# First tiles split on ScalarE and VectorE, chunk operands reloaded a quarter at a time, the gate's shift behind the first chunk, the last activation by halves

## The chip, the cores and the metric

One Trainium2 chip; the program runs on 8 NeuronCores at once. Each core computes 128 of the 1024 tokens of the result and, for these, everything before them that they need. The metric is the device time of the slowest core, in microseconds (us). PE is TensorE, DVE is VectorE, ACT is ScalarE, POOL is GpSimd, SP is SyncE, which here only issues DMAs.

## The reference

Two blocks of a language model on one sequence of 1024 tokens with 1024 channels, all in float32. The change touches the first block only:

```python
xn = rms_norm(h, pre_mix_g)
p  = xn @ w_in                       # 1536 conv columns, 1824 RWKV columns
gB, gC, hA = split(p[..., :1536])
y_a = gC * causal_dwconv(gB * hA, conv_a_w)
q  = p[..., 1536:]
q  = q + (token_shift(q) - q) * shift_mu
r, k, v, wd, ad, gd = split(q)
g  = sigmoid(gd) @ g2                # 160 gate columns
y  = wkv7(r, decay, k, v, kk, a)     # recurrent state, chunks of 64 tokens, 8 heads
y_b = (head_group_norm(y) + bonus) * g
h  = h + rms_norm(concat(y_a, y_b) @ w_out, post_mix_g)
f  = causal_dwconv(rms_norm(h, pre_ffn_g) @ w_up, ffn_conv_w) + ffn_conv_b
gate, up = split(f)
h  = h + rms_norm((gelu(gate) * up) @ w_down, post_ffn_g)
# then the second block: two attentions, gates, an MLP of 4096, a gated embedding
```

## The kernel before

**Split products.** Activations lie transposed, 128 channels on the partitions and 1024 tokens along them. Weights come in units of 128 x 1024 (512 KB), 120 of them, through two buffers `w_raw`. Each unit is split into a high part `w_hi` and the rest `w_lo` (float32r), each activation tile likewise into `hi` and `lo`, and a product is three matmul pairs: hi by hi, hi by lo, lo by hi (`unit`, L612 to L621). `split` (L581) makes both parts on POOL; for the units in `ACT_HIGHS` ACT makes the high part. The semaphore `w_ready` counts split units, `w_used` used ones. SP loads unit n once `w_ready` has reached n - 1 (L553), so one buffer ahead.

**Start.** SP issues par, cst, the tiles of x with the units 0 and 1 among them, and two tables (L541 to L550). For each of the eight tiles of x ACT makes the square into `sq` and `u1_hi`; DVE adds the square to `sums` and makes `u1_lo` (L1335 to L1338). The next square waits for the addition, since there is one `sq`. POOL splits units 0 and 1. PE runs `first_two` (L646): the units 0 and 1, four k steps of one, four of the other, then by turns, each step waiting for its `u1_lo`. After it comes `sum_squares` (two float32 matmuls with ones), on which the factor `rs` rests (ACT: Ln, Exp) and with it every eviction.

**Units 2 to 26.** PE fills the waits of the RWKV preparation with k steps of the other units. `UNITS_IN1` is 27, so the input stage uses units 0 to 26; `U_OUT1` is 27 as well. The last two units (the 160 gate columns) run by halves of the tokens (`last_two`, L669), and `u1_half_read` tells when the first half of u1 is no longer wanted.

**Reload.** kap, bet and the products w were written to HBM. `reload` (L520) fetches them into the place of u1, in four groups of 256 tokens (`GR` = 4; four chunks each). A group is kap and bet (512 KB each) and two parts of `w_all` (256 KB each), and counts on `chunks_in[g]`. It stands behind the load of unit 28: groups 0 and 1 behind `u1_half_read`, then the wait for unit 26, the conv half `ya_raw`, the wait for the gate's shift (`d_sh.at(14, "mix")`), `g2`, groups 2 and 3, dist, and only then the loads of unit 29 and on.

**Chunk loop.** 16 chunks of 64 tokens. PE turns bet, k and v (`turn_chunk`), forms the pair products, closes the blocks of the inverse (`off_first`, `off_second`), then z, u, the new state s and the output, with `fill` steps of the output product `w_out` (jobs, L831) and of the gate product (L849) between. DVE works its queue in order: for each chunk the copies of z and u (L1563), `masked_pairs` (L1547), the state (L1575, L1578). Ahead of the loop stand `keep_off(0)` (L1502: waits for group 0, multiplies it with a mask), `evicted(14)` (L1354), two `masked_pairs` and `mixed_in(14)` (L1359), the gate's shift. At the head of chunks 1, 5 and 9 stands `keep_off` of group 1, 2, 3, which waits for `chunks_in` of that group. On PE the turn of chunk 0 for s = 1 waits for the eviction of unit 26, `off_first` for `keep_off(0)`. ACT copies the turned chunk (L2131), `f_m` (L2136), then `gate_scaled(1)` (L1975, into `sums`), then `inv_all` (L2142), for which PE waits before z, then `gate_sigmoid(1)`.

**Last tile of the first FFN.** 22 tiles of gate and up columns. DVE evicts, runs three taps of the convolution on each (L1661, L1667), ACT the gelu. In the last tile (L1695) the product with the gelu, `f_hi` (ACT, L2312) and `f_lo` already go by halves of the tokens, behind three taps on the whole width. PE's `last_down` of half b waits for `lo{b}` (L1052).

## Time and profile before

| | |
|---|---|
| runs | 1786.55, 1796.78, 2019.19 us; median 1796.78 |
| profiled execution | 1796.87 us, span of the slowest core (core 5) 1794.8 us, so 2.1 us lie around the span |
| spans of the 8 cores | 1783.8, 1773.6, 1782.6, 1771.5, 1793.4, 1794.8, 1779.3, 1770.7 us |
| busy on core 5 | PE 95%, PE weight load 73%, DVE 58%, ACT 30%, POOL 24% |
| input stage | to 362 us |
| chunk loop | 375 to 557 us |
| first FFN | about 657 to 1391 us |

Busy shares say which engine has work, not what ends last. PE is near its limit over long stretches; the places at which it is idle are read from the rows of the trace, where the bracket behind an instruction gives the idle time before it and what ended it. Instructions that follow each other closely with the same form are merged in a row (xN), so a row's duration spans N of them.

### The profile page before, as it was taken

To read this page: it belongs to the slowest core of one execution; us is meant where nothing else is said; L and a number is where in the kernel's file an instruction comes from. 1 tells how busy PE (TensorE), PEld (TensorE's weight loads), DVE (VectorE), ACT (ScalarE), POOL (GpSimd) and SP (SyncE) were. 2 spreads that over 40 slices of the span, in tenths; PEclk is the share of its full clock that TensorE was granted. 3 is DMA by queue.
4 is the path that set the end of the run, shared out by engine and by line. 5 is a ranking of instruction groups with operands and counts; after the bars stand their busy time and mean duration, and the time that the engine had idled before them with its cause. 6 is when DMAs were issued, how large, how long until landed. Compare 5 with 4: busy or idle time off the path is not lost.

```text
span 1794.8 us, 24664 instructions; the slowest of 8 cores (1770.7 to 1794.8 us)
## 1 busy us (share of the span) xinstructions
PE 1702.9 (95%) x10670; PEld 1318.0 (73%) x10670; DVE 1043.6 (58%) x1094; ACT 539.5 (30%) x702; POOL 437.8 (24%) x174
## 2 busy tenths in 40 slices
PE   5999999979997889999999999999999899999998
PEld 4777788868775657888888888888886477565784
DVE  5366689733354487575575575566565743323783
ACT  4344311133353263111111111111112640053773
POOL 2444342232322512222222222222221255000000
PEclk9999999979998999999999999999999899999887
DMA  5122353462326401111111111111110012674991
GB/s 168 47 89 88 91 156 96 130 184 73 111 71 206 152 24 47 47 47 58 48 47 48 47 47 47 47 48 51 55 48 24 24 48 72 202 266 142 339 327 50
DMA packets 77594, 175.61 MB, mean 98 GB/s; under 512 B 26408, under 2 KB 32936, under 8 KB 77488
## 3 DMA queue, kind: packets, MB, share of 16 engines
q1 hardware_dynamic: 43312, 137.44, 24.7%
q10 hardware_dynamic: 34176, 36.61, 6.7%
q8 instruction: 84, 1.38, 0.3%
q14 instruction: 22, 0.18, 0.0%
HBM read 154.07 MB, written 19.92 MB: 97 GB/s over the span
## 4 chain that ended last, share of the span: by engine, by line
PE 86%; DVE 4%; DMA 3%; ACT 2%; issue 2%; POOL 1%; SPq 0%; ACTq 0%; DVEq 0%; POOLq 0%
PE ps L620 40%; PE ps L1004 12%; PE ps L1245 5%; PE ps L1074 4%; PE ps L831 3%; PE ps L735 2%; PE ps L1107 2%; PE ps L1121 2%; PE ps L961 2%; PE ps L974 2%; PE ps L1021 2%; PE ps L642 1%; PE ps L768 1%; DMA o<-o_scr 1%; PE ps L1040 1%
## 5 line engine op out<-in xcount | busy, mean ns | idle before, releaser
L591 POOL TENSOR_TENSOR w_lo<-w_raw,w_hi 128x1024 fp32r<-128x1024 f32 x120 | 304.7, 2539 | 640.5 <-ACT w_hi L2096 636.7
L620 PE MATMUL ps<-u_hi,w_hi 128*128 128x512 f32 x1072 | 338.0, 397 | 25.5 <-DVE u_lo L1330 21.8
L620 PE MATMUL ps<-u_lo,w_hi 128*128 128x512 f32 x1072 | 332.2, 391 | 0.0
L620 PE MATMUL ps<-u_hi,w_lo 128*128 128x512 f32 x1072 | 331.5, 390 | 0.0
L620 PEld LDWEIGHTS ps<-u_hi,w_hi 128*128 128x128 f32 x1072 | 201.8, 189 | 73.9 <-issue 24.7
L620 PEld LDWEIGHTS ps<-u_lo,w_hi 128*128 128x128 f32 x1072 | 202.5, 189 | 42.6
L620 PEld LDWEIGHTS ps<-u_hi,w_lo 128*128 128x128 f32 x1072 | 202.3, 189 | 42.6
L579 POOL TENSOR_TENSOR w_hi<-w_raw,cst 128x1024 fp32r<-128x1024 f32 x48 | 124.1, 2585 | 413.0 <-PE ps L620 136.9
L2096 ACT ACTIVATE w_hi<-w_raw 128x1024 fp32r<-128x1024 f32 x72 | 76.3, 1060 | 325.6 <-PE ps L620 234.2
L1681 DVE TENSOR_TENSOR o<-o,ps 128x1024 f32<-128x1024 f32 x72 | 87.6, 1216 | 44.3 <-PE ps L1004 43.7
L1004 PE MATMUL ps<-f_hi,w_hi 128*128 128x512 f32 x320 | 99.8, 393 | 0.2
L1004 PE MATMUL ps<-f_lo,w_hi 128*128 128x512 f32 x320 | 98.7, 390 | 0.0
L1004 PE MATMUL ps<-f_hi,w_lo 128*128 128x512 f32 x320 | 98.6, 389 | 0.0
L1329 DVE TENSOR_TENSOR own_lo<-ring,own_hi 128x1024 fp32r<-128x1024 f32 x64 | 75.7, 1222 | 21.9 <-ACT own_hi L2414 21.3
L1686 DVE TENSOR_TENSOR fpg<-ps,rs 128x1024 f32<-128x1024 f32 x22 | 27.0, 1226 | 100.6 <-PE ps L620 100.5
L2315 ACT ACTIVATE f_hi<-sq 128x1024 fp32r<-128x1024 f32 x21 | 22.3, 1063 | 177.0 <-DVE sq L1702 177.0
L1690 DVE TENSOR_TENSOR fpu<-ps,rs 128x1024 f32<-128x1024 f32 x22 | 27.0, 1226 | 83.4 <-PE ps L620 83.4
L2414 ACT ACTIVATE own_hi<-ring 128x1024 fp32r<-128x1024 f32 x64 | 65.8, 1056 | 19.8 <-PE ps L1245 19.8
L1004 PEld LDWEIGHTS ps<-f_hi,w_hi 128*128 128x128 f32 x320 | 59.3, 188 | 16.1 <-DVE o L1681 3.9
L1004 PEld LDWEIGHTS ps<-f_lo,w_hi 128*128 128x128 f32 x320 | 60.1, 188 | 12.7
L1004 PEld LDWEIGHTS ps<-f_hi,w_lo 128*128 128x128 f32 x320 | 60.1, 188 | 12.7
L1661 DVE TENSOR_SCALAR sq<-fpu,par 128x1024 f32<-128x1024 f32 x22 | 63.2, 2874 | 0.8
(358 smaller groups left out, 2927.4 us busy)
## 6 DMA issues: line engine op xcount, KB each, us to landing
w_raw<-weights SPq DMA_DIRECT2D x120, 512.0 KB, 3.5
ring<-own_weights SPq DMA_DIRECT2D x114, 512.0 KB, 9.4
x<-xT SPq DMA_DIRECT2D x8, 512.0 KB, 13.3
o_scr<-o_st ACTq DMA_DIRECT2D x16, 256.0 KB, 2.4
o<-o_scr ACTq DMA_DIRECT2D x2, 2048.0 KB, 21.3
h<-xT ACTq DMA_DIRECT2D x8, 512.0 KB, 9.8
bon_scr<-q ACTq DMA_DIRECT2D x4, 512.0 KB, 2.7
kap_scr<-k_st ACTq DMA_DIRECT2D x4, 512.0 KB, 3.4
```

Of the source, the lines that this page charges most:

```text
L579: return nc.gpsimd.tensor_tensor(dst, src, ones, ALU.mult)
L591: nc.gpsimd.tensor_tensor(w_lo[s][:], w_raw[s][:], w_hi[s][:].bitcast(F32), ALU.subtract).then_inc(w_ready, 1)
L620: ins = mm(acc[:, c], w[s][:, k, :], x[:, c], start=start and j == 0, stop=stop and j == 2)
L831: ins = mm(ps[1][:, HT:], w[n % 2][:, NP * (j % 2) + k, :], x[b][:, k, :], start=k + q == 0, stop=k == NP - 1 and q == 2)
L1004: ins = mm(ps[2 + m % 2][:, c], w[u % 2][:, 4 * t + g, :], x[:, b, c], start=t + q == 0, stop=t == 1 and q == 2)
L1074: ins = mm(ps[j % 2][:, c], w[n % 2][:, k, :], x[:, k, c], start=k == 0 and q == 0, stop=k == KT - 1 and q == 2)
L1245: ins = mm(acc[:, c], x[:, k, :], w[:, c], start=first and k + j == 0, stop=last and k == KT - 1 and j == 2)
L1329: return V.tensor_tensor(dst, src, hi.bitcast(F32), ALU.subtract)
L1661: V.tensor_scalar(dst[:], src[:, 2:], par[:, bass.ds(tile_ + fc + 4 * NF1, 1)], par[:, bass.ds(tile_ + PAR["ffn_conv_b"], 1)], ALU.mult, A ...
L1681: V.tensor_tensor(o1[:, m, :], o1[:, m, :], ps[2 + m % 2][:], ALU.add).then_inc(*d_fa.inc(f"add{m}"))
L2096: A(w_hi[n % 2][:], w_raw[n % 2][:], ACT.Copy).then_inc(*a_wh.inc("hi"))
L2414: A(own_hi[n % HB][:], ring[n % RING][:], ACT.Copy).then_inc(*a_wh.inc("hi"))
```

## The change

- SP: `cst` is issued behind the fourth tile of x instead of ahead of the first; unit 1 behind the third tile instead of the fourth.
- Units 0 and 1 are split by ACT (high) and DVE (low), not by POOL. The engines' order per tile of x is now u1_hi, then the square (ACT); u1_lo, then the addition of the square before it (DVE). The squares have two buffers. A two-column Square on ACT, ahead of the wait for `par`, stands before everything else.
- PE's order of the first two units: 3, 3, three steps each by turns, then 0, 0, 1, 1. Only `sum_squares` waits for cst.
- `reload` becomes `first_reload` (group 0, conv half, g2, group 1 behind the first u of chunk 0) and `chunks_reload(2)`, `chunks_reload(3)` behind the loads of units 31 and 33.
- `keep_off(0)` comes behind `evicted(14)`. `mixed_in(14)`, `gate_scaled(1)` and `gate_sigmoid(1)` move into chunk 0.
- In the last FFN tile the three taps of the up columns go by halves too.

```diff
-ACT_HIGHS = tuple(INVERSE_HIGHS) + tuple(range(U_FFN1 + 2, U_IN2))
+ACT_HIGHS = (0, 1) + tuple(INVERSE_HIGHS) + tuple(range(U_FFN1 + 2, U_IN2))
...
+            def chunks_reload(g):
+
+                n = T // GR
+                t = slice(g * n, g * n + n)
+                for dst, src in ((kap, kap_scr), (bet, bet_scr)):
+                    sp.dma_start(dst[:, :, t], src[:, :, t].rearrange("i p t -> p i t")).then_inc(chunks_in[g], 16)
+                for hh in range(2):
+                    sp.dma_start(w_all[:].rearrange("p i c t -> p i (c t)")[half_of(1 - hh), :, t],
+                                 wall_scr[:, half_of(hh), t].rearrange("i p t -> p i t")).then_inc(chunks_in[g], 16)
+
+            def first_reload():
 
                 for out in (kap_out, bet_out, wall_out):
                     sp.wait_ge(out, 16 * NP)
+                sp.wait_ge(u1_half_read, 1)
+                chunks_reload(0)
+                sp.wait_ge(w_used, UNITS_IN1)
+                conv_half(0)
+                sp.wait_ge(*d_sh.at(14, "mix"))
+                sp.dma_start(g2[:], g2_in).then_inc(g2_in_sem, 16)
+                sp.wait_ge(*p_r.at(0, "u", 1))
+                chunks_reload(1)
...
             sp.dma_start(par[:], params).then_inc(par_in, 16)
-            sp.dma_start(cst[:], consts).then_inc(consts_in, 16)
             for m in range(KT):
                 sp.dma_start(x0[:, m, :], x_in[m]).then_inc(x_ld[m], 16)
                 if m == 0:
                     load(0, 0)
+                if m == 2:
+                    load(1, 1)
                 if m == 3:
-                    load(1, 1)
+                    sp.dma_start(cst[:], consts).then_inc(consts_in, 16)
...
                     if 2 * i + s == UNITS_IN1 + 1:
-                        reload()
+                        first_reload()
+                    if 2 * i + s == U_OUT1 + 4:
+                        chunks_reload(2)
                     if 2 * i + s == U_OUT1 + 5:
                         conv_half(1)
+                    if 2 * i + s == U_OUT1 + 6:
+                        chunks_reload(3)
+                        sp.dma_start(dist[:], dists).then_inc(dist_in, 16)
...
-                for n in [0] * 4 + [1] * 4 + [0, 1] * 4:
+                for n in [0] * 3 + [1] * 3 + [0, 1] * 3 + [0, 0, 1, 1]:
...
+            def first_weight_low(n):
+                dve.wait_ge(a_wh.sem, n + 1)
+                lo_of(w_lo[n][:], w_raw[n][:], w_hi[n][:]).then_inc(w_ready, 1)
+
             for m in range(KT):
-                add_square(m)
                 dve.wait_ge(*a_x.at(m, "hi"))
                 lo_of(u1_lo[:, m, :], x0[:, m, :], u1_hi[:, m, :], pcol("pre_mix_g", m)).then_inc(*d_x.inc("lo"))
+                if m == 0:
+                    first_weight_low(0)
+                if m:
+                    add_square(m - 1)
+                if m == 2:
+                    first_weight_low(1)
+            add_square(KT - 1)
...
-            keep_off(0)
             dve.wait_ge(ya_out, 16 * NP)
             evicted(14, GATE1 + 1)
+            keep_off(0)
             for s in range(2):
                 masked_pairs(0, s)
-            mixed_in(14, 14, sg[:, 1, :])
...
+                if c == 0:
+                    mixed_in(14, 14, sg[:, 1, :])
...
+                    for q in (2, 1, 0):
+                        tap(q, 0)
+                    dve.wait_ge(*a_f.at(p, "gelu"))
+                    product(0)
+                    tap(2, 1)
+                    tap(1, 1)
+                    low(0)
+                    tap(0, 1)
+                    product(1)
+                    low(1)
...
             def square(m, src):
-                if m:
-                    act.wait_ge(sq_added, m)
-                A(sq[:], src, ACT.Square).then_inc(sq_done, 1)
+                if m > 1:
+                    act.wait_ge(sq_added, m - 1)
+                A(sq_x[m % 2][:], src, ACT.Square).then_inc(sq_done, 1)
+
+            def first_weight_high(n):
+                act.wait_ge(w_landed[n], 16)
+                A(w_hi[n][:], w_raw[n][:], ACT.Copy).then_inc(*a_wh.inc("hi"))
 
             def root():
                 act.wait_ge(ss_done, 1)
+                act.wait_ge(var_done, 1)
                 A(rs[:], ps[1][:], ACT.Ln, bias=pcol("rms_eps"), scale=1.0 / D).then_inc(var_done, 1)
-                act.wait_ge(var_done, 1)
+                act.wait_ge(var_done, 2)
                 A(rs[:], rs[:], ACT.Exp, scale=-0.5).then_inc(rs_done, 1)
 
 
+            act.wait_ge(in1_freed, 1)
+            A(rs[:, 0:2], t1[:, 0:2], ACT.Square).then_inc(var_done, 1)
             act.wait_ge(par_in, 16)
 
             for m in range(KT):
                 act.wait_ge(x_ld[m], 16)
+                A(u1_hi[:, m, :], x0[:, m, :], ACT.Copy, scale=pcol("pre_mix_g", m)).then_inc(*a_x.inc("hi"))
+                if m == 0:
+                    first_weight_high(0)
                 square(m, x0[:, m, :])
-                A(u1_hi[:, m, :], x0[:, m, :], ACT.Copy, scale=pcol("pre_mix_g", m)).then_inc(*a_x.inc("hi"))
+                if m == 2:
+                    first_weight_high(1)
...
-            gate_scaled(1)
             off_second(0)
-            gate_sigmoid(1)
...
+                if c == 0:
+                    gate_scaled(1)
...
                 if c == 0:
                     conv_hi(0)
+                    gate_sigmoid(1)
```

## Rows read from the trace of the kernel before

**Rows 1.** The page: busy us of each engine, share of the span, instructions.
```profile
PE 1702.9 (95%) x10670; PEld 1318.0 (73%) x10670; DVE 1043.6 (58%) x1094; ACT 539.5 (30%) x702; POOL 437.8 (24%) x174
```

**Rows 2.** Timeline of the start: start us, us, engine, line, operation, [idle before <- releaser].
```profile
9.18 1.28 ACT L1955 ACT_TABLE_LOAD   x1 [9.18 <-DMA x<-xT]
...
10.53 2.35 POOL L579 TENSOR_TENSOR w_hi<-w_raw,cst 128x1024 fp32r<-128x1024 f32 x1 [10.09 <-DMA w_raw<-weights]
...
13.35 3.37 DVE L1330 SCALAR_TENSOR_TENSOR u_lo<-x,par,u_hi 128x1024 fp32r<-128x1024 f32 x1
...
16.87 1.19 PE L620 MATMUL ps<-u_hi,w_hi 128*128 128x512 f32 x2 [16.87 <-DVE u_lo L1330]
...
20.23 3.49 POOL L579 TENSOR_TENSOR w_hi<-w_raw,cst 128x1024 fp32r<-128x1024 f32 x1 [4.59 <-DMA w_raw<-weights]
...
28.14 1.22 PE L620 MATMUL ps<-u_hi,w_hi 128*128 128x512 f32 x2 [4.97 <-DVE u_lo L1330]
...
31.55 1.28 DVE L1330 SCALAR_TENSOR_TENSOR u_lo<-x,par,u_hi 128x1024 fp32r<-128x1024 f32 x1
...
32.70 1.14 ACT L1969 ACTIVATE u_hi<-x,par 128x1024 fp32r<-128x1024 f32 x1
...
32.83 1.23 DVE L1321 TENSOR_TENSOR sums<-sums,sq 128x1024 f32<-128x1024 f32 x1
```

**Rows 3.** Timeline at the first units' end; 24 matmuls at full clock (chain).
```profile
46.41 2.37 POOL L579 TENSOR_TENSOR w_hi<-w_raw,cst 128x1024 fp32r<-128x1024 f32 x1 [19.41 <-PE ps L620]
...
47.46 1.88 PE L637 MATMUL ps<-sums,cst 128*128 128x512 f32 x4
...
51.26 0.80 PE L620 MATMUL ps<-u_hi,w_hi 128*128 128x512 f32 x2 [1.92 <-POOL w_lo L591]
...
81.08 5.45 PE ps L620 x24
```

**Rows 4.** Stretches: busy us of each engine, granted clock of PE, DMA share, GB/s.
```profile
5.00:7.00 2.00, 0.00 (x0) 0.00 (x0) 0.00 (x0) 0.00 (x0) 0.00 (x0) 1.00 0.95 285
...
48.00:56.00 8.00, 6.08 (x18) 4.02 (x17) 3.35 (x6) 4.61 (x4) 7.84 (x4) 0.79 0.23 66
```

**Rows 5.** Timeline at the head of the chunk stage, by engine.
```profile
363.33 0.45 PE L768 MATMUL ps<-cst,bet 64*64 64x64 f32 x8 [1.07 <-DMA w_all<-wall_scr]
...
363.22 3.10 DVE L1502 TENSOR_TENSOR w_all<-w_all,cst 128x1024 f32<-128x1024 f32 x1 [2.52 <-DMA w_all<-wall_scr]
366.25 1.21 DVE L1354 TENSOR_TENSOR t<-ps,rs 128x1024 f32<-128x1024 f32 x1
...
373.26 1.14 ACT L1975 ACTIVATE sums<-t,par 128x1024 f32<-128x1024 f32 x1
```

**Rows 6.** SP's issue of group 2's w_all, and all eight issues to landing.
```profile
377.17 2.29 SPq L537 DMA_DIRECT2D w_all<-wall_scr  x2
...
DMA to landing us min/median/max: 8.5/10.2/11.7
```

**Rows 7.** Timeline of chunks 0 and 1, PE and DVE.
```profile
384.39 0.27 PE L735 MATMUL ps<-u_m,turns 64*64 64x64 f32 x2 [2.37 <-issue]
...
387.97 0.29 DVE L1563 COPY z_m<-ps 128x128 f32<-128x128 f32 x1 [0.69 <-PE ps L735]
...
391.94 0.37 PE L768 MATMUL ps<-cst,kv 64*64 64x64 f32 x2 [2.37 <-issue]
...
393.25 0.29 DVE L1563 COPY u_m<-ps 128x128 f32<-128x128 f32 x1 [3.71 <-PE ps L735]
```

**Rows 8.** Timeline of the last FFN tile, by engine.
```profile
1361.38 2.97 DVE L1661 TENSOR_SCALAR sq<-fpu,par 128x1024 f32<-128x1024 f32 x1
1364.39 2.61 DVE L1667 SCALAR_TENSOR_TENSOR sq<-fpu,par,sq 128x1024 f32<-128x1024 f32 x2
...
1361.41 2.39 POOL L591 TENSOR_TENSOR w_lo<-w_raw,w_hi 128x1024 fp32r<-128x1024 f32 x1 [8.48 <-ACT w_hi L2096]
...
1369.26 0.70 PE L1040 MATMUL ps<-f_hi,w_hi 128*128 128x512 f32 x1 [3.74 <-DVE f_lo L1329]
```

More of the change, by code:

```diff
@@ L579, in copy, with split @@
                 return nc.gpsimd.tensor_tensor(dst, src, ones, ALU.mult)
-            def split(n, s, it, first=False):
+            def split(n, s, it):
                 pool.wait_ge(w_landed[s], 16 * it + 16)
-                if not first:
-                    pool.wait_ge(w_used, n - 1)
+                pool.wait_ge(w_used, n - 1)
                 if n in ACT_HIGHS:
@@ L593, in _ @@
             pool.wait_ge(consts_in, 16)
-            for s in range(2):
-                split(s, s, 0, first=True)
             for i in range(1, UNITS // 2):
@@ L1317, in add_square @@
                 if m == 0:
[L1318 removed]
+                    V.tensor_copy(sums[:], sq_x[0][:]).then_inc(sq_added, 1)
                 else:
                     dve.wait_ge(sq_added, m)
[L1321 removed]
+                    V.tensor_tensor(sums[:], sums[:], sq_x[m % 2][:], ALU.add).then_inc(sq_added, 1)
             def factor():
@@ L1694, in round1 @@
                 dve.wait_ge(*a_f.at(p, "gelu"))
-                if last:
-                    for b, c in enumerate(HALVES):
-                        V.tensor_tensor(cu[:, c], cu[:, c], cg[:, c], ALU.mult).then_inc(*d_fl.inc(f"prod{b}"))
-                    for b, c in enumerate(HALVES):
-                        dve.wait_ge(*a_fl.at(0, f"hi{b}"))
-                        lo_of(f_lo[:, t, c], cu[:, c], f_hi[:, t, c]).then_inc(*d_fl.inc(f"lo{b}"))
-                    return
                 V.tensor_tensor(cu[:], cu[:], cg[:], ALU.mult).then_inc(*d_f.inc("prod"))
```

48 lines of the change are left out of this document (26 added, 22 removed).

## The prediction

> **What bounds the kernel now.** I read the page's first part, then the timeline of the three places that the change touches, by engine, and the stretches with the granted clock. PE is busy for 95% of the span [rows 1], and from 56 us on through the input stage it never stops. A change that makes another engine faster is worth nothing there; what counts is the time in which PE waits. The reader is to see three such places. At the start PE's first matmul comes at 16.87 us, when DVE has u1_lo of tile 0; it then stops again for 4.97 us, and the first two units are done at 47.46 [rows 2, 3]. Behind them it waits 1.92 us for POOL's split of unit 2 [rows 3]. At the head of the chunk stage it waits for the eviction of unit 26, which stands in DVE's queue behind `keep_off(0)` [rows 5]. In the last FFN tile it waits 3.74 us for `f_lo` [rows 8]. The profiled execution took 1796.87 us, the span being 1794.8; the median of the runs is 1796.78, the same, so the sum is made against 1796.87. The fastest run shown, 1786.55, is 10 us below it: the slowest core scatters by that much.
>
> **Start.** x of tile 0 had landed at 9.18 [rows 2], with `cst` (557 KB) ahead of it in SP's queue. At 285 GB/s [rows 4] that is 2.0 us, and one issue less is some 0.4, of which I take 0.2: x lands at 7.0. The table load of 1.28 us that followed the landing [rows 2] now lies in the wait before it. Unit 0 had landed by 10.53, now by 8.3. Then ACT's high part (1.1, like u_hi's 1.14) and DVE's low part (1.3, like u_lo's 1.28) give w_ready at 10.7, and PE starts at 10.8 instead of 16.87. POOL no longer works beside DVE: u_lo took 3.37 beside POOL's split and 1.28 alone [rows 2].
>
> DVE now has eight u_lo (1.28), eight additions (1.23) and two w_lo, in all 22.6 us; ACT 18 instructions (u_hi, squares, w_hi) of at most 1.14, 20.5. PE needs 96 matmuls of 0.227 us (24 in 5.45) [rows 3], 21.8, and some 2 more at the low clock at the beginning. So PE is the longest of the three, if it is fed. Three steps of unit 0 take 10.8 to 17. On DVE low 0, unit 0's low, low 1, add 0, low 2, add 1, unit 1's low end at about 18, on condition that unit 1 has landed by 15.3. It had landed at 20.2 on this core [rows 2], but cst and one tile of x (1.08 MB) are now behind it, 3.8 us at 285 GB/s [rows 4], so 16.4, which puts unit 1's low at 19. The 78 matmuls left are 17.7 us, so PE ends between 35.8 (fed) and 39.5 (unit 1 later still by 1, and again at the low clock). I take 36.5, nearer to the fed end since DVE's last u_lo comes at 29 to 31, well ahead: **11.0 us** against 47.46. Below nothing it can't be: no operation has become longer.
>
> Unit 0 is now done two steps (2.7 us) ahead of unit 1 instead of one (1.36). POOL's split of unit 2 takes 4.85 us from there [rows 3], and PE's sum of squares 1.9 behind unit 1: the wait falls from 1.92 to 0.3. **1.6 us**. From 48 to 56 us the mean granted clock was 0.79 [rows 4], that is 1.7 us of an 8 us stretch, at 1.2 GHz behind that wait; with 0.3 us of idling it should stay at 2.4 GHz. **1.7 us**, low end 0. The start gives 14.3 (8 to 15.5). Everything behind it up to 362 us has PE without a pause, so it arrives there whole.
>
> **Head of the chunk stage.** With `evicted(14)` first, unit 26 is evicted at 362.3 to 363.5 instead of from 366.25 [rows 5]; the turn for s = 1 starts 3.9 us sooner. `keep_off(0)` (3.10 beside POOL) then ends at 366.6 and `off_first`, which needs it, comes at 367.7: it stays hidden behind PE's turns and pair products, and if group 0 landed 2 us later it wouldn't. Taking `gate_scaled` (1.14) from between `f_m` and `inv_all` [rows 5] gives 0.8. z of chunk 0 starts 4.7 us sooner. In chunk 0 the moved 1.14 on ACT delays `f_m` for the state by 0.5, the moved shift (1.29) on DVE the addition of the state by 0.7. Its sigmoid has the rest of the chunk.
>
> PE's turn for s = 0 waited 1.07 us for group 0's `w_all` while groups 0 and 1 were both under way [rows 5]. I take the landing as 1 us sooner with group 0 alone. The Trainium skill, page DMA: Bandwidth & Descriptors, section Queues, rings and completion order, says that on each DMA engine descriptors are consumed in ring order; by that rule group 1, issued later, took nothing from group 0 and the 1.07 stays, and the sum would be 0.4 us less.
>
> **Group 1, the new wait.** Group 1 is now issued behind g2, thus behind the gate's shift in chunk 0, and behind u. The shift ended at 375.7 and will at 377.8; group 2's two w_all went out in 377.17 to 379.46 [rows 6], so group 1's will go at about 379.5 to 380.5. w_all landed 8.5 to 11.7 us after issue, median 10.2 [rows 6]: group 1 is there at 390. `keep_off(1)` heads DVE's queue of chunk 1, and behind it stand the copies of z. It ends at 391.3, where the copy of z was at 387.97 [rows 7]: of the 5.9 us by which chunk 0 would be early nothing is left at z. But the gap of 2.37 us called issue ahead of 391.94 [rows 7] lies in that wait, so u is at about 392.7 against 393.25: 0.5 us won at chunk 1, with bounds from the landings of minus 1 and plus 4.
>
> The same gap stands in chunk 0 (ahead of 384.39) [rows 7]; both come while groups 2 and 3 land. The later reloads now land in chunks 2 to 3 and 6 to 7, in which PE has just as dense a stream of instructions. I charge one such gap, 2.4 us (bounds none and three, 7.2). `keep_off(2)` and `(3)` cost nothing: their groups go out about 411 and 451 and are wanted 12 us later than they land. The loads of units 29 to 34 keep their times, as each is ruled by `w_used`. **Chunk stage: minus 1.9 us** (minus 8 to plus 4).
>
> **Last FFN tile.** The first tap took 2.97 because it ended only when POOL's w_lo was out of the way (1361.41 + 2.39 = 1363.8) [rows 8]; half of it ends 0.25 sooner. The other two taps, 2.61, become 1.36 by halves and the product of half 0 keeps its place, then two half taps (1.1) run where half 0's second product stood (0.65), while ACT makes the high part. `f_lo` of half 0 comes 1.3 us sooner. Half 1's comes 0.8 later, but PE needs it only 5 us after half 0's. **1.3 us** (0 to 2).
>
> **Sum.** 14.3 - 1.9 + 1.3 = 13.7 us: 1796.87 - 13.7 = 1783.2, about 0.8%.
>
> **Rivals.**
> (a) The instruction gaps and the late group weigh in full: the start gives 12, the chunk stage costs 8, the end 0.5: 1792.4. For it speak the two equal gaps while DMAs were dense; against it that other dense stretches with longer matmuls show none. The Trainium skill, page Advanced Engine Details and Errata, section ISA Cache, gives 256 instructions a cache line: by that a chunk's roughly 460 PE instructions fetch about twice, and three reloads would meet four or more fetches, 1788 to 1790. Chance 0.15.
> (b) The start is fed late: unit 1 lands no earlier than the 20.2 of now, as with many DMAs under way they share the rate. Then its low part ends at 22.6 and PE at 42, the clock falls again: 5.5 instead of 11 at the start, 1788.7. Tile and unit landings before are hidden behind DVE, which speaks neither way. Chance 0.17.
> (c) Group 1 lands early (8.5 us after issue) and the gaps vanish with the thinner DMA: plus 4 in the chunk stage, 1777.3. Chance 0.17.
> (d) Slower than before: group 1 lands in the middle of chunk 1 much too late, since g2, group 1 and the loads of units 29 and 30 (3.1 MB) are now in one train and the eight cores read together. Each us behind 390 costs one; from 404, that is 24 us after issue, the change loses. The longest here was 11.7 [rows 6]. At 30 us after issue: 1803. Chance 0.03.
> (e) The reload by quarters changes nothing because chunk 0 was bound elsewhere: 14.3 + 1.3 = 15.6, 1781.3; it lies within my own range.
> My forecast, with (e), has 0.48.
>
> **How the numbers follow.** The range takes in (a), (b) and (c) with the scatter of the slowest core around each, of which 10 us were seen: 1771 to 1794. About one in ten lies on each side. A measurement of this kernel tells some 2% (36 us) from no change. No case reaches it: faster than 1761 would need twice my sum and more, 0.02; slower than 1833 twice (d), 0.02; within, 0.96.
>
> **What would show it.** In the changed profile: PE's first matmul near 10.8 and `sum_squares` near 36.5; no POOL work before that; a clock near 1 behind unit 2's start and a wait under 0.5 us. In the chunk stage, `keep_off(1)` released by DMA after 8 to 9 us of idle DVE; chunk 1's u, less the start's gain, within 2 us of 393; no gap called issue at its head. In the last tile a wait of PE of 2.4 us instead of 3.74. I am wrong if unit 1's high part waits long for its landing, if PE idles after 375 us more than now beyond chunk 1, or if the 14 us of the start are given back before 362 us.

## The result and the profile after

The changed kernel takes 1776.46 us (median of 20 runs, 1773.54 to 1949.19). The kernel before, 20 runs beside it, takes 1787.61 us (1784.86 to 2019.19). The ratio is 0.9937, 95% interval 0.9919 to 0.9956: by the ratio 11.3 us faster, 0.6%, well inside the 2% band. The medians are of all runs, the ratios leave out executions in which the cores of a die ran at a lower clock; in one sitting of the experiments (group 3 twice, halves apart, the first two parts of the start) cores 6 and 7 ran so all the time, with medians of 1888 to 1909 us for every kernel, and there only the traces of cores 0 to 5 are read and no total times are compared.

The profiled execution of the changed kernel took 1791.91 us, its span 1789.8 us on core 2. That core is one of a pair that lost some 17 us to the clock later on (last section), so positions below are medians over the cores, read from the traces of both kernels. They are in us from the span's start; the last column is the gain. The place of z or u of a chunk is the start of VectorE's first copy of it.

| place | before | after | earlier by |
|---|---|---|---|
| first matmul | 16.6 | 10.7 | 5.9 |
| `sum_squares` | 46.5 | 34.9 | 11.6 |
| unit 2's first product | 50.3 | 37.4 | 12.9 |
| end of the input stage's products | 360.1 | 347.0 | 13.1 |
| z of chunk 0 | 373.4 | 354.4 | 19.0 |
| z of chunk 1 | 385.3 | 372.8 | 12.5 |
| u of chunk 1 | 391.0 | 374.3 | 16.7 |
| z of chunk 2 | 404.4 | 387.9 | 16.5 |
| z of chunk 4 | 424.9 | 412.7 | 12.2 |
| z of chunk 15 | 542.8 | 532.3 | 10.5 |
| span | 1780.9 | 1769.7 | 11.2 |

The page's busy times, which answer to [rows 1]:

```profile
PE 1706.2 (95%) x10670; PEld 1318.4 (74%) x10670; DVE 1039.0 (58%) x1099; ACT 540.8 (30%) x705; POOL 425.6 (24%) x170
```

PE does the same 10670 matmuls. POOL has four instructions less (the splits of units 0 and 1), DVE five more, ACT three more.

**The start**, timeline of core 2 (start us, us, engine, line, operation, idle before and its releaser), against [rows 2, 3]:

```profile
0.74 1.28 ACT L2018 ACT_TABLE_LOAD   x1 [0.74 <-PEq L2706]
5.67 1.15 ACT L2023 ACTIVATE u_hi<-x,par 128x1024 fp32r<-128x1024 f32 x1 [3.43 <-DMA x<-xT]
8.35 1.06 ACT L2007 ACTIVATE w_hi<-w_raw 128x1024 fp32r<-128x1024 f32 x1 [1.53 <-DMA w_raw<-weights]
14.31 1.04 ACT L2007 ACTIVATE w_hi<-w_raw 128x1024 fp32r<-128x1024 f32 x1
...
9.43 1.23 DVE L1335 TENSOR_TENSOR w_lo<-w_raw,w_hi 128x1024 fp32r<-128x1024 f32 x1 [1.22 <-ACT w_hi L2007]
...
10.71 1.22 PE L626 MATMUL ps<-u_hi,w_hi 128*128 128x512 f32 x2 [10.71 <-DVE w_lo L1335]
...
34.94 1.88 PE L643 MATMUL ps<-sums,cst 128*128 128x512 f32 x4
...
37.43 0.73 PE L626 MATMUL ps<-u_hi,w_hi 128*128 128x512 f32 x2 [0.61 <-POOL w_lo L599]
```

x of tile 0 lands at 5.67 instead of 9.18; the table load lies in front of it. Unit 1's high part at 14.31 has no idle time before it, so the tile had landed. After its first matmul PE waits for nothing until unit 2 (on four of the other cores once, for unit 1's low part, at most 0.56 us). There the wait is 0.61 us instead of 1.92, and the first pair takes 0.73 us; the granted clock from 37 to 45 us is 1.00 on every core.

**The head of the chunk stage**, core 7, VectorE and SP (SPq rows are issues), against [rows 5, 7]:

```profile
347.30 1.23 DVE L1371 TENSOR_TENSOR t<-ps,rs 128x1024 f32<-128x1024 f32 x1 [1.70 <-PE ps L683]
348.44 2.80 DVE L1519 TENSOR_TENSOR w_all<-w_all,cst 128x1024 f32<-128x1024 f32 x1
...
354.50 0.29 DVE L1579 COPY z_m<-ps 128x128 f32<-128x128 f32 x1 [2.33 <-PE ps L741]
...
358.08 1.27 DVE L1376 SCALAR_TENSOR_TENSOR sg<-t,derived,sums 128x1024 f32<-128x1024 f32 x1
...
372.96 1.22 DVE L1519 TENSOR_TENSOR w_all<-w_all,cst 128x1024 f32<-128x1024 f32 x1 [11.71 <-DMA w_all<-wall_scr]
374.11 0.48 DVE L1579 COPY z_m<-ps 128x128 f32<-128x128 f32 x2
...
360.26 0.51 SPq L526 DMA_DIRECT2D bet<-bet_scr  x1
360.81 2.16 SPq L528 DMA_DIRECT2D w_all<-wall_scr  x2
```

The eviction comes first, then `keep_off(0)`, as ordered. Then `keep_off(1)` at 372.96 has stood at the head of VectorE's queue for 11.71 us, with the copies of z of chunk 1 behind it: group 1's `w_all` went out at 360.81 to 362.97 and landed some 10 us later. PE's side of that wait, and its clock around it (stretches: busy us of PE, PEld, DVE, ACT, POOL, granted clock, DMA share, GB/s):

```profile
374.45 0.47 PE L760 MATMUL ps<-kap_r,kv 64*64 64x128 f32 x2 [10.84 <-DVE z_m L1579]
```

```profile
362.00:374.00 12.00, 1.60 (x80) 1.47 (x79) 1.03 (x1) 3.82 (x5) 4.50 (x1) 0.66 0.84 255
374.00:390.00 16.00, 14.78 (x234) 11.13 (x238) 3.38 (x12) 2.27 (x6) 1.26 (x1) 0.83 0.06 23
```

PE works 1.60 of 12 us, and then at a mean clock of 0.83 for 16 us. That is the largest hole that the change leaves.

**The last tile**, core 7, against [rows 8]:

```profile
1347.92 2.70 DVE L1718 TENSOR_SCALAR sq<-fpu,par 128x512 f32<-128x512 f32 x1
1350.66 1.54 DVE L1722 SCALAR_TENSOR_TENSOR sq<-fpu,par,sq 128x512 f32<-128x512 f32 x2
1352.30 0.69 DVE L1729 TENSOR_TENSOR sq<-sq,sums 128x512 f32<-128x512 f32 x1
1352.91 0.54 DVE L1718 TENSOR_SCALAR sq<-fpu,par 128x512 f32<-128x512 f32 x1
1353.48 0.75 DVE L1722 SCALAR_TENSOR_TENSOR sq<-fpu,par,sq 128x512 f32<-128x512 f32 x1
1354.16 0.68 DVE L1335 TENSOR_TENSOR f_lo<-sq,f_hi 128x512 fp32r<-128x512 f32 x1
...
1347.94 2.39 POOL L599 TENSOR_TENSOR w_lo<-w_raw,w_hi 128x1024 fp32r<-128x1024 f32 x1 [8.49 <-ACT w_hi L2155]
...
1353.03 0.63 ACT L2372 ACTIVATE f_hi<-sq 128x512 fp32r<-128x512 f32 x1 [5.25 <-DVE sq L1729]
...
1354.98 0.47 PE L1046 MATMUL ps<-f_hi,w_hi 128*128 128x512 f32 x1 [2.93 <-DVE f_lo L1335]
```

The wait is 2.93 us (2.92 to 2.93 on the cores, against 3.73 to 3.74 before). The half-wide first tap still takes 2.70 us and ends 0.3 us after POOL's operation of 2.39; the same tap on the other half, with no POOL beside it, takes 0.54. The high part is there at 1353.66, but `f_lo` starts at 1354.16: it stands behind the second of the two half taps put in front of it.

### The profile page after: what moved, and what is told of

It reads as the page before. It is cut to its first block, busy times and chain, and to the rows that moved or that the text cites. A ratio compares the mean times of both kernels' runs of the same rounds, so it can differ in the third digit from the quotient of the medians.

```text
span 1789.8 us, 24663 instructions; the slowest of 8 cores (1761.0 to 1789.8 us)
## 1 busy us (share of the span) xinstructions
PE 1706.2 (95%) x10670; PEld 1318.4 (74%) x10670; DVE 1039.0 (58%) x1099; ACT 540.8 (30%) x705; POOL 425.6 (24%) x170
## 4 chain that ended last, share of the span: by engine, by line
PE 86%; DVE 5%; DMA 4%; ACT 2%; issue 1%; POOL 1%; SPq 0%; ACTq 0%; DVEq 0%; POOLq 0%
PE ps L626 41%; PE ps L1010 12%; PE ps L1080 4%; PE ps L1251 4%; PE ps L837 3%; PE ps L741 2%; PE ps L967 2%; PE ps L1027 2%; PE ps L1113 2%; PE ps L1127 2%; PE ps L980 2%; PE ps L648 1%; PE ps L683 1%; DMA o<-o_scr 1%; PE ps L1046 1%
## 5 line engine op out<-in xcount | busy, mean ns | idle before, releaser
L599 POOL TENSOR_TENSOR w_lo<-w_raw,w_hi 128x1024 fp32r<-128x1024 f32 x118 | 297.7, 2523 | 653.8 <-ACT w_hi L2155 650.2
L626 PE MATMUL ps<-u_hi,w_hi 128*128 128x512 f32 x1072 | 339.5, 398 | 12.2 <-DVE w_lo L1335 10.7
L626 PEld LDWEIGHTS ps<-u_hi,w_hi 128*128 128x128 f32 x1072 | 203.4, 190 | 60.4 <-DVE w_lo L1335 10.7
L588 POOL TENSOR_TENSOR w_hi<-w_raw,cst 128x1024 fp32r<-128x1024 f32 x46 | 118.9, 2585 | 426.2 <-PE ps L626 147.7
L1335 DVE TENSOR_TENSOR own_lo<-ring,own_hi 128x1024 fp32r<-128x1024 f32 x64 | 75.2, 1221 | 15.4 <-ACT own_hi L2474 13.6
L1010 PEld LDWEIGHTS ps<-f_hi,w_hi 128*128 128x128 f32 x320 | 60.4, 191 | 15.6 <-DVE o L1699 3.5
L1679 DVE TENSOR_SCALAR sums<-fpg,par 128x1024 f32<-128x1024 f32 x22 | 63.3, 2879 | 0.8
## 6 DMA issues: line engine op xcount, KB each, us to landing
ring<-own_weights SPq DMA_DIRECT2D x114, 512.0 KB, 11.4
```

The costliest lines, as they stand in the source:

```text
L588: return nc.gpsimd.tensor_tensor(dst, src, ones, ALU.mult)
L599: nc.gpsimd.tensor_tensor(w_lo[s][:], w_raw[s][:], w_hi[s][:].bitcast(F32), ALU.subtract).then_inc(w_ready, 1)
L626: ins = mm(acc[:, c], w[s][:, k, :], x[:, c], start=start and j == 0, stop=stop and j == 2)
L1010: ins = mm(ps[2 + m % 2][:, c], w[u % 2][:, 4 * t + g, :], x[:, b, c], start=t + q == 0, stop=t == 1 and q == 2)
L1335: return V.tensor_tensor(dst, src, hi.bitcast(F32), ALU.subtract)
L1679: V.tensor_scalar(dst[:], src[:, 2:], par[:, bass.ds(tile_ + fc + 4 * NF1, 1)], par[:, bass.ds(tile_ + PAR["ffn_conv_b"], 1)], ALU.mult, A ...
```

## The experiments

**Theory.** The start carries a gain of 13 us. The gate shift and the order of VectorE give a few us more. The reload by quarters takes much of that back, since group 1 is issued behind u of chunk 0 and lands after chunk 1 wants it. **Rivals.** The chunk stage loses for another reason (the gaps called issue, the clock), or the reload by quarters is what makes the start's gain arrive at all.

All positions below are medians over the cores as in the table above.

**Start alone.** The kernel before with the start of the changed one (all of its start hunks, nothing in the reload, the gate or the last tile):

```
+ACT_HIGHS = (0, 1) + tuple(INVERSE_HIGHS) + ...
+sq_x = (sq, q1)
...
 reload(), gate_scaled(1), mixed_in(14, ...), conv of the last tile: as before
```

> The kernel before with the changed start alone (ScalarE and VectorE split the first two weight tiles, the constants behind the x tiles, the new order of the first products); reload, gate shift and last tile as before. Theory (the start carries the whole gain): in the changed kernel unit 2 starts 13 us earlier and in1 ends 13.1 us earlier than before, the chunk stage then gives 2 to 3 back. So this kernel should end about 13 us before the kernel before (ratio about 0.993), and its z of chunk 4 should stand about 13 us earlier than before on an undisturbed core. Rival (the reload by quarters is what turns a start gain into an end gain; alone the start gain is taken back where the chunks wait for transfers): under 8 us, with new DMA waits at the head of the chunk stage. A second rival: the gap at the head of the chunk stage that the kernel before has (two gaps of 2.1 to 2.8 us between 377 and 391 us) grows because all four groups now land closer to the first chunks.

Measured: 1772.7 us, ratio 0.9908 (0.9882 to 0.9935), that is 3.8 us less than the full change and 15.5 less than the kernel before by the medians, where 13 were expected. The end of the input stage stands at 347.2 (12.9 earlier), z of chunk 0 at 358.6 (14.8), z of chunk 4 at 409.5 (15.4), z of chunk 15 at 526.4 (16.3). The start's gain arrives whole and needs nothing of the rest, so the first rival falls. The second falls too: the gaps called issue of over 1 us between 345 and 470 us sum to a mean of 6.0 us on cores 0 to 5, as in the kernel before. The rest of the change, taken together, costs time.

**The old reload.** The changed kernel, with groups 0 and 1 issued together and groups 2 and 3 together, as before:

```
-first_reload(); chunks_reload(2) at U_OUT1 + 4; chunks_reload(3) at U_OUT1 + 6
+reload()      # groups 0, 1 behind u1_half_read; conv_half(0), g2, groups 2, 3
```

> The changed kernel with the reload as before (groups 0 and 1 together at the first unit's half, groups 2 and 3 together behind the first half of ya), gate shift, start and last tile as changed. Theory (group 1 is issued too late in the changed kernel: it is issued at about 360 us, lands at about 373, and keep_off(1) at the head of VectorE's queue waits 11.7 us, so that z of chunk 1 loses 6.5 of its 19.1 us): with group 1 beside group 0 keep_off(1) waits under 1 us, PE's gap of 10.8 us before u of chunk 1 is gone, z of chunk 2 stands 6 us earlier than in the changed kernel; the two gaps called issue come back to chunks 0 and 1 (groups 2 and 3 landing there) and go from chunks 2 and 6, in total the same 5 us; the whole ends about 5 us before the changed kernel (ratio to before 0.990). Rival (groups 2 and 3 beside each other delay the first chunks by as much as group 1's wait did, which the quarter reload was to avoid): within 2 us of the changed kernel.

Measured: 1766.29 us, ratio 0.9862 (0.9805 to 0.9918), 10.2 below the changed kernel, where 5 were expected. z of chunk 1 is at 364.0 instead of 372.8, z of chunk 4 at 405.0 instead of 412.7, z of chunk 15 at 522.4 instead of 532.3. Core 7, VectorE's masking and z of chunk 1:

```profile
362.94 1.21 DVE L1512 TENSOR_TENSOR w_all<-w_all,cst 128x1024 f32<-128x1024 f32 x1
364.39 0.29 DVE L1572 COPY z_m<-ps 128x128 f32<-128x128 f32 x1 [0.24 <-PE ps L734]
```

No wait before the masking. PE in the two stretches shown above of the changed kernel, and its gap called issue:

```profile
362.00:374.00 12.00, 6.92 (x221) 5.26 (x220) 5.23 (x15) 5.25 (x10) 4.52 (x1) 1.00 0.87 235
374.00:390.00 16.00, 14.14 (x199) 11.30 (x199) 1.63 (x5) 3.28 (x8) 4.74 (x2) 0.79 0.59 167
```

```profile
375.08 0.26 PE L734 MATMUL ps<-kap_r,s_m 64*64 64x64 f32 x1 [3.89 <-issue]
```

PE works 6.92 of the 12 us instead of 1.60. It meets a gap of 3.89 us afterwards, which the changed kernel does not have there. The size of the gain, 10.2 instead of 5, came from z of chunk 1 being held 8.8 us, not 6.5 as I had read from the loss against chunk 0.

**Group 1 early.** The changed kernel with group 1 right behind group 0:

```
     chunks_reload(0)
+    chunks_reload(1)
     ...
-    sp.wait_ge(*p_r.at(0, "u", 1))
-    chunks_reload(1)
```

> The changed kernel with group 1's reload issued directly behind group 0's; groups 2 and 3 as changed. Theory (group 1's lateness and group 2 and 3's landing are separate costs): keep_off(1) waits under 1 us, z of chunk 2 6 to 8 us earlier than in the changed kernel, the issue gaps of 2.4 to 2.8 us stay at chunks 2 to 3 and 6 to 7; the end 6 us earlier than the changed kernel, about 1770 us, ratio 0.990. Rival A (what the changed kernel loses at chunks 1 to 4 is not group 1's wait but the low clock of TensorE after it and the issue gaps): only 2 us or less. Rival B (group 1 behind group 0 delays group 0 and so chunk 0): z of chunk 0 2 us or more later than in the changed kernel.

Measured: 1769.45 us (1766.51 to 1772.84), ratio 0.9882 (0.9833 to 0.993). z of chunk 0 is at 354.4 in the median as in the changed kernel, so rival B falls, though not on every core: with group 1 behind it the second `w_all` of group 0 lands 9.5 us after its issue instead of 7.8 (medians of the eight cores; 7.0 to 13.2 against 6.3 to 10.4). On core 1 PE waits 4.39 us for the group and z of chunk 0 stands at 359.0; on the other seven it stands at 353.6 to 355.7, against 353.5 to 354.8 on all cores of the changed kernel. z of chunk 2 is at 378.9, 9.0 earlier; z of chunk 15 at 522.7, level with the old reload. Group 1's lateness makes the loss; when groups 2 and 3 go out is worth next to nothing. The gaps stayed at the later places, on core 7 up to this one:

```profile
393.74 0.36 PE L740 MATMUL ps<-turns,pairs 64*64 64x64 f32 x1 [5.24 <-issue]
```

**Masking one chunk later.** The reload of the changed kernel, VectorE's `keep_off(1)` to `(3)` behind chunks 1, 5 and 9:

```
-if c and c % (NCH // GR) == 1 and c < NCH - NCH // GR:
+if c and c % (NCH // GR) == 2 and c < NCH - NCH // GR:
```

> The changed kernel with VectorE's masking of groups 1, 2 and 3 one chunk later in its queue (ahead of z of chunks 2, 6 and 10 instead of 1, 5 and 9); the reload not touched. Theory (group 1's late landing costs because keep_off(1) heads VectorE's queue ahead of z of chunk 1): group 1 lands at 373 us, chunk 1 no longer waits for it: z and u of chunk 1 stand about 8 us earlier, and group 1 is then ready when chunk 2 asks; 4 to 6 us before the changed kernel. Rival (the product of the next chunks on TensorE needs group 1 just as early, so that the wait moves from VectorE to TensorE): z of chunk 2 where it is in the changed kernel, 1 us or less. Group 2's and 3's maskings are in either case free of a wait.

Measured: 1779.24 us, ratio 0.9922 (0.9884 to 0.9959), with runs from 1767.42 to 1910.1; by time alone it can't be told from the changed kernel. The traces can tell: z of chunk 1 is at 362.1 (10.7 earlier), z of chunk 2 at 382.0 (5.9), z of chunk 4 at 407.2 (5.6), z of chunk 15 at 526.4 (5.9). Some 6 of the 10 us come back with the transfer left where it is. Core 7:

```profile
370.33 1.23 DVE L1519 TENSOR_TENSOR w_all<-w_all,cst 128x1024 f32<-128x1024 f32 x1 [1.68 <-DMA w_all<-wall_scr]
381.01 0.29 DVE L1579 COPY z_m<-ps 128x128 f32<-128x128 f32 x1 [9.45 <-PE ps L741]
```

```profile
371.60 0.26 PE L741 MATMUL ps<-kap_r,s_m 64*64 64x64 f32 x1 [4.08 <-issue]
```

The wait for group 1 is down to 1.68 us. z of chunk 2 is held by PE, which lost 4.08 us to a gap called issue while group 1 and two weight tiles landed. In the changed kernel PE stood still at that time anyway.

**Group 3 twice.** Group 1 early, and group 3's data transferred twice, so that three groups land between chunks 2 and 8 instead of two:

```
 conv_half(1)
+chunks_reload(3)
 ...
+sp.wait_ge(chunks_in[3], 16 * 4)
 chunks_reload(3)          # consumers wait for 16 * 8
```

> The kernel with group 1 early, and group 3 reloaded twice, once at about 415 us and once more with the same data at about 437 us (VectorE and TensorE wait for the second landing). Theory (each landing of a group of some 1300 packets holds TensorE's instruction packet back, queue q8 of the trace, by 2 us or more, which is the gap called issue): there are now three such places instead of two, at about 390, 415 to 428 and 437 to 445 us, each with a q8 packet 2 to 3.5 us ahead of the gap's end and 2 to 5 us of gap; z15 stands 2 to 5 us later against z4 than in the kernel with group 1 early. Rival (the gaps belong to a place in TensorE's code or to the low clock, and the transfers only happen beside them): gaps of over 2 us at the two old places alone.

Measured: on core 3 three gaps, at the landing of each of the three groups (beside one of 1.28 us at 363.7 us, before them). Below them the DMA view of the 0.5 us in which a packet of the instruction queue lies: from 387.5, 426.5 and 439.5 us (packets, MB, share of 16 engines).

```profile
390.31 0.27 PE L742 MATMUL ps<-turns,pairs 64*64 64x64 f32 x1 [2.50 <-issue]
...
429.22 0.27 PE L775 MATMUL ps<-cst,bet 64*64 64x64 f32 x1 [1.12 <-issue]
...
442.39 0.21 PE L742 MATMUL ps<-turns,pairs 64*64 64x64 f32 x1 [2.98 <-issue]
```

```profile
q8 instruction: 1, 0.02, 16.4%
...
q8 instruction: 1, 0.02, 12.8%
...
q8 instruction: 1, 0.02, 15.7%
```

The packet came 2.6 to 2.8 us before the gap's end, each time. The issue gaps of over 1 us between 345 and 470 us sum to a mean of 7.5 us on cores 0 to 5, against 5.4 with group 3 once, and from z of chunk 0 to z of chunk 15 it takes 170.0 us instead of 168.2 (168.1 in the kernel with halves apart, measured beside it). So a third landing costs about 2 us, a size that is only roughly known: the sum differs from core to core by more (5.7 to 8.6 here, 2.0 to 7.8 with group 3 once). The rival, a fixed place in PE's code, falls: a gap stands where there was none. The gap added is smaller (1.12 on this core) than the 2 to 5 expected.

**Halves apart.** Group 1 early, kap and bet of groups 2 and 3 one weight tile ahead of their w_all:

```
+if 2 * i + s == U_OUT1 + 3:  chunks_reload(2, (0,))     # kap, bet
 if 2 * i + s == U_OUT1 + 4:  chunks_reload(2, (1,))     # w_all
 ...                                                      # group 3: + 5 and + 6
```

> The kernel with group 1 early, and groups 2 and 3 each in two parts one weight tile (22 us) apart: kap and bet first, w_all behind. The same bytes and packets, four bursts of half the size. Theory (the gap grows with the backlog in front of the instruction packet): the gaps fall to under 1.5 us each and the sum of the issue gaps on a core between 380 and 450 us falls from 2.5 to 10 us to under 3 us; the end 2 to 5 us earlier than the kernel with group 1 early, about 1765 us. Rival (any burst that fills the 16 engines holds the packet back by the same 2.4 us, whatever its length): four places instead of two, sum as before or larger, the end the same or 2 us later.

Measured: the gaps sum to a mean of 5.8 us on cores 0 to 5 against 5.4 with group 1 early, and from z of chunk 0 to z of chunk 15 it takes 168.1 us against 168.2. No gain is seen, as the rival has it; whether the end moved was not measured. In the window of the expectation, 380 to 450 us, the sum falls from a mean of 4.3 to 2.7 us, but the first half of group 2 now lands near 370, ahead of that window, and brings a gap of 1.3 to 3.3 us there on all six cores. Later gaps were smaller (1.13, 1.25 and 1.66 us on core 3) but there were more of them, so the theory's under 1.5 us each fails. The edit also did less than it was meant to: on cores 0 to 5 group 2's parts were issued some 20 us apart or more, but group 3's `w_all` followed its kap and bet by 2 to 3 us (core 0: 419.1 and 419.9, then 422.0), so there were three bursts and not four, and group 3 was not tested in halves.

**The parts of the start.** Three edits of the changed kernel, each read at PE's first matmul and at unit 2. First, GpSimd splits units 0 and 1 again, the constants ahead of x:

```
-ACT_HIGHS = (0, 1) + tuple(INVERSE_HIGHS) + ...
+ACT_HIGHS = tuple(INVERSE_HIGHS) + ...
+for s in range(2): split(s, s, 0, first=True)     # POOL
-first_weight_high(n), first_weight_low(n)         # ACT, DVE
+sp.dma_start(cst[:], consts) ahead of x
```

> The changed kernel with GpSimd splitting the first two weight tiles again and the constants ahead of the x tiles again; ScalarE's and VectorE's order for x, the two squares buffers and the order of the first products stay as changed. Theory (the gain at the start comes from taking GpSimd and the constants out of the path of the first tiles): the first product of TensorE falls back from 10.7 to about 16.5 us, unit 1's to well above 20 us, unit 2 starts at 45 to 50 us instead of 37.4: 8 us or more of the 13 are gone. Rival (the two squares buffers and the x order carry it): unit 2 at 40 us or earlier.

Second, the constants alone ahead of x; third, the old order of products:

```
+sp.dma_start(cst[:], consts) ahead of x
```

> The changed kernel with the constants' transfer ahead of the x tiles again, all else as changed. Theory (the constants are 8 of the transfers that stand ahead of the first x and weight tiles and no more than their transfer time can be lost): the x tiles and the first weight tile land 1 to 3 us later, first product at 12 to 13 us instead of 10.7, unit 2 1 to 2 us later than the 37.4 us. Rival (later arrivals are hidden by the splits on ScalarE and VectorE): first product and unit 2 within 0.5 us of the changed kernel.

```
-for n in [0] * 3 + [1] * 3 + [0, 1] * 3 + [0, 0, 1, 1]:
+for n in [0] * 4 + [1] * 4 + [0, 1] * 4:
```

> The changed kernel with the old order of the first two units' products ([0]*4, [1]*4, [0,1]*4), all else as changed. Theory (the order with both units' last products together takes away the clock drop and the wait ahead of unit 2, 2 to 3 us; the transfers, the splits and the two squares buffers carry the other 10): unit 2 at 38 to 40 us instead of 37.4. Rival (products of the two units that meet x tiles not yet there hold TensorE back): unit 2 at 41 us or later. Rival B (the order is worth nothing): within 0.5 us.

Measured, medians of cores 0 to 5 (the changed kernel there: first matmul 10.7, unit 2 at 37.6; the kernel before: 16.6 and 50.6): with GpSimd's splits and the constants 16.0 and 44.9; with the constants alone 12.5 and 39.9; with the old order 10.5 and 39.7. So GpSimd's splits are 5.0 of the 13 (as the difference of the first two), the constants 2.3, the order 2.1: about 1.3 of that is the longer wait for unit 2, the rest PE waiting for `u1_lo` near 18 us. Without both of the first two, unit 2 is still 5.7 us earlier than before; that part belongs to the order of products and to what else the start changes for ScalarE and VectorE together, and was not split further. The expectation "8 us or more of the 13 are gone" was narrowly missed: 7.3 were. Core 3 of the first:

```profile
12.72 3.46 DVE L1338 SCALAR_TENSOR_TENSOR u_lo<-x,par,u_hi 128x1024 fp32r<-128x1024 f32 x1 [2.25 <-ACT u_hi L2021]
...
9.41 3.27 POOL L587 TENSOR_TENSOR w_hi<-w_raw,cst 128x1024 fp32r<-128x1024 f32 x1 [8.96 <-DMA w_raw<-weights]
...
15.16 1.22 PE L628 MATMUL ps<-u_hi,w_hi 128*128 128x512 f32 x2 [15.16 <-POOL w_lo L599]
```

VectorE's low part takes 3.46 us beside GpSimd instead of 1.28, and PE waits for GpSimd's w_lo until 15.16. Core 7 of the third, unit 2:

```profile
40.16 0.72 PE L626 MATMUL ps<-u_hi,w_hi 128*128 128x512 f32 x2 [1.95 <-POOL w_lo L599]
```

The wait is back at 1.95 us, on all eight cores, and the pair behind it takes 0.72 us as in the changed kernel: the clock did not fall here. It did on cores 1 and 3 (next section).

**The best combination.** The old reload again, beside two mixtures: the old reload with the masking one chunk later, and group 1 early with halves apart and the masking later (edits as above).

> The changed kernel with the old reload, once more beside the next two. Theory: it ends 20 to 22 us before the kernel before (ratio 0.988, as first measured 0.986), the fastest or level with the next two.

> The changed kernel with the old reload, and VectorE's masking of groups 1, 2 and 3 one chunk later in its queue. Theory (with group 1 on time the masking's place costs only its own 1.2 us in a queue that has idle time): the end within 1 us of the kernel with the old reload alone. Rival (the masking's 1.2 us ahead of z stand on the chunk's chain, three times): 2 to 3.5 us earlier.

> Group 1 early, groups 2 and 3 in halves 22 us apart, the maskings one chunk later. Theory (each burst costs one delay of TensorE's instruction packet of about 2.4 us with a low clock behind it, and the masking's place is worth little): within 2 us of the kernel with the old reload, on either side. Rival (four places instead of two): 3 to 5 us later than it.

Measured: 1765.34 us, ratio 0.9848 (0.9788 to 0.9908); 1767.8 us, 0.986 (0.9811 to 0.9909); 1766.93 us, 0.9857 (0.9774 to 0.994). The three are level within what three to six runs each can tell; their traces agree, with spans of 1758.2, 1757.4 and 1756.7 us (medians over the cores). By the medians the first ends 24 us before the kernel before, where 20 to 22 were expected, and the second ends 2.5 us after the first, where 1 was. The simplest is the first: **the change without its new reload**, 1765 to 1766 us. It beats the kernel before by 1.4 to 1.5% (the ratios; 22 and 24 us by the medians) and the changed kernel by 10 us. The masking's place is worth nothing that these runs show once group 1 is on time.

## Why the prediction was right, and where a step failed

The forecast was 1783.2 us and the result is 1776.46, inside the range and in the "within 2%" band. The effect was forecast as 13.7 us and measured as 11.3. Most of the distance lies in the base: the sum was made against a profiled execution of 1796.87, and the kernel before has a median of 1787.61 over 20 runs, 9.3 lower. That execution was long because cores 4 and 5 lost 12 us and more near its end (last section). The prediction had seen one run of 1786.55 and took the median of three.

- **Start, right.** First matmul 10.7 (forecast 10.8), `sum_squares` 11.6 earlier (11.0), wait for unit 2 0.61 (0.3). Rival (b), unit 1 landing no earlier, is refuted by the 14.31 row without idle time.
- **The clock term, 1.7 us, failed.** It was taken from one core's 0.79 [rows 4]. From unit 2 to the end of the input products took 309.4 to 309.5 us on six of the eight cores before and 310.1 and 311.0 on the other two (cores 0 and 5, the latter being the one I read); after, it took 309.4 on seven and 309.9 on one. With the old order of products alone the wait is back on all cores, and two of the eight lose 1.6 us (311.0), core 7 with its 1.95 us wait nothing. So the term is real on a core or two, and worth 0.2 us in the mean over the cores and nothing in the median.
- **Gate shift, right in mechanism.** z of chunk 0 was to start 4.7 us sooner, 5.9 with the rest, and came 6.0 sooner (end of input products to z: 13.4 to 7.4 us). Against the start alone, which takes 11.4, it is 4.0.
- **Group 0 alone lands sooner, borne out.** 1 us was taken. In the changed kernel PE waits for its `w_all` on three cores only, at most 1.57 us; with group 1 right behind it, on five, up to 4.39. The other reading, that the 1.07 us stays, is not what these two show.
- **Group 1, the new wait: the mechanism was right, its time and the judgement of its price failed.** Landing about 10 us after issue, masking at the head of VectorE's queue, a gap of 2.4 us hidden in the wait: all as described, with 11.7 us of idle (core 7) instead of 8 to 9. But the issue came sooner: the shift, behind which it stands, was to end 7.6 us after z of chunk 0 and ended 4.9 after it (core 7, 354.50 to 359.35). Less the start's 13.1, z of chunk 1 was to come 3.3 us later and came 0.6 later; u of chunk 1 was to come 0.5 sooner and came 3.6 sooner in the medians and 3.5 on core 5, which the prediction had read (2.1 in the mean over the cores). On that core it is outside the 2 us that the prediction had set as its sign.
- **The price.** The prediction priced the wait against chunk 1 of the kernel before and called it even. It is even only because the kernel before wastes as much there: against the old reload in the changed kernel the new reload costs 8.8 us at z of chunk 1 and about 10 at the end. Rival (e), "the reload by quarters changes nothing", was priced at 1781.3, a gain of 15.6; the kernel without it gains 22 to 24. Some 4 of the difference is the gate shift, whose gain (e) dropped together with the reload, although they are separate parts.
- **Gaps called issue, charged too low.** One more gap was charged, 2.4 us. From u of chunk 1 to z of chunk 15 took 151.7 us before and 157.9 after, a loss of 6.2 (4.9 in the mean over the cores). The sum of the gaps over the whole stage hides this (6.0 us before, 5.3 after on cores 0 to 5): before, nearly all of them lie ahead of u of chunk 1, after, behind it, near 402 and 444 us. Behind u of chunk 1 they sum to 0.9 us before and 4.2 after (means of eight cores). Most of the rest is a lower clock behind the first of them. From 398 to 412 us the granted clock is 0.88 on cores 1, 2, 3, 5 and 7 and 1.00 on the other three (below, core 7 and core 0); from z of chunk 3 to z of chunk 4 the five lose 1.7 to 1.8 us beyond the gap itself, the three 0.2.

```profile
398.00:412.00 14.00, 11.22 (x237) 8.88 (x229) 2.96 (x11) 3.69 (x10) 0.00 (x0) 0.88 0.52 154
...
398.00:412.00 14.00, 11.93 (x323) 9.76 (x325) 3.66 (x12) 4.20 (x11) 3.23 (x2) 1.00 0.27 80
```

- **Chunk stage as a whole, near by luck.** Forecast a loss of 1.9 (0.5 - 2.4); from the end of the input products to z of chunk 15 it was 182.7 before and 185.3 after, a loss of 2.6 (3.6 - 6.2). Two terms missed by 3.1 and 3.8 us in opposite ways (by 1.6 and 2.5 in the means). Rival (a) had the kind of these gaps right (an instruction packet goes ahead of each, last section), but a loss of 8; rival (c) falls with the gaps, which did not vanish, and rival (d) with the landing, about 10 us after issue and not 24.
- **Last tile, size off.** Forecast 1.3, measured 0.8. The prediction's own pieces (0.25 + 1.25 - 0.45) give 1.05. The two taps on half the width then took 1.64 us from row to row (1350.66 to 1352.30) and not 1.36.

Sum by these rows: 13.1 - 2.6 + 0.8 = 11.3, as measured; the means over the cores give 2.9 for the chunk stage, so the match is no closer than some tenths. Open in part: with the start alone, the chunk stage gains a further 3.4 us in the medians (z of chunk 15 16.3 earlier, the input stage 12.9), 1.2 in the means. The cores scatter by more than that: from the end of the input products to z of chunk 0 it takes 12.7 to 13.3 us on the four cores of that run on which `keep_off(0)` waited for group 0 (0.3 to 4.1 us), 9.4 to 10.7 on the others. So part of it is the scatter of that landing; whether all of it is, is not shown.

## What to carry to other kernels

Judge each part of a change against the kernel with all the other parts, not against the kernel before: a part that looks even may only be eating what another part won. A later transfer is free only as long as nothing that waits for it heads a queue; here one masking held z of the next chunk for 8.8 us, and issuing the transfer right behind the first group cost nothing in the median over the cores and some 4 us on one of eight. A sum can come out near while its terms miss in opposite ways, so compare place by place. Before predicting to a few us, take the base from several runs and a clock or wait term from all the cores.

## What the runs showed of the hardware

**PE's gaps called issue come with its instruction packets.** The DMA view has a queue of its own for them, q8. In the changed kernel, core 7, PE ran dry at 400.86 and went on 2.78 us later:

```profile
400.63 0.22 PE L741 MATMUL ps<-turns,pairs 64*64 64x64 f32 x1
403.62 0.36 PE L741 MATMUL ps<-turns,pairs 64*64 64x64 f32 x1 [2.78 <-issue]
```

and from 400.5 to 401.0 us the queues carried:

```profile
q1 hardware_dynamic: 186, 0.19, 104.6%
q8 instruction: 1, 0.02, 14.6%
```

A packet of 16 KB, 1.17 us long (14.6% of 16 engines for 0.5 us), beside a reload that fills all 16. The packet before it had come at 390.8, the next came at 404.8; elsewhere between 380 and 450 they are 3.7 to 8.6 us apart. All 220 gaps called issue of over 1 us between 345 and 470 us, on all cores of eleven traces (all but the three parts of the start), end 2.2 to 3.8 us after the start of a q8 packet. The Trainium skill, page Advanced Engine Details and Errata, section ISA Cache, gives lines of 16 KB and 256 instructions; the trace agrees, with 17 packets from 380 to 475 us for 2161 matmuls and 2164 weight loads, 254 per packet. Why the packet comes late, queueing behind the reload or a late request, is not shown. That it happens at a group's landing is, by the kernel with group 3 twice; that group 2 in two halves costs about as much as in one, too, within the scatter of the cores.

**A stop can be followed by slower work.** The mean granted clock of the 16 us from 374 us was 0.83 behind the gap of 10.84 us and 0.79 around and behind that of 3.89 us; within them it stood at 0.50, that is 1.2 GHz, for 5 to 7 us and then came back to 1.00. A short stop does it on some cores only: after the wait of 1.95 us in the kernel with the old order of products the clock fell to 0.50 on cores 1 and 3 (mean 0.89 from 40 to 56 us) and stayed at 1.00 on core 7; behind the gap of 1.4 to 3.0 us near 402 us it fell on five cores of eight.

**A pair of neighbouring cores loses some 17 us to the clock.** From the second copy of z of chunk 15 to the first down product of the last tile takes 812.2 to 813.9 us on six cores of the changed kernel, 830.6 and 831.3 us on cores 2 and 3. Core 2 and core 4, same stretches:

```profile
540.00:700.00 160.00, 142.69 (x464) 98.53 (x463) 97.70 (x106) 62.07 (x88) 53.43 (x21) 0.84 0.37 109
700.00:860.00 160.00, 159.99 (x672) 132.37 (x671) 98.27 (x66) 25.24 (x24) 34.30 (x14) 0.93 0.15 46
```

```profile
540.00:700.00 160.00, 141.56 (x521) 101.30 (x522) 107.11 (x110) 63.77 (x88) 53.24 (x22) 0.95 0.33 106
700.00:860.00 160.00, 159.95 (x703) 131.40 (x702) 102.59 (x72) 25.13 (x24) 33.87 (x15) 1.00 0.15 50
```

The clock column is 0.84 and 0.93 against 0.95 and 1.00, with nearly the same busy time. In the kernel before, cores 4 and 5 were the pair, in another stretch: from that product to the end they take 436.8 and 434.9 us against 421.4 to 424.4 on the others, with a granted clock of 0.84 and 0.85 from 1650 to 1770 us. Why it meets a pair, and which, is not shown. The loss is larger than the whole effect of the change, so the slowest core of one profiled execution is the wrong place to read such an effect from.
